# Causal convolution of q and k on TensorE: 128x128 diagonal matmuls against 32x32 diagonal blocks on sixteen tiles of the array

### What does this kernel compute?

```python
def causal_conv(x, w):
    S = x.shape[1]
    xp = jnp.pad(x, ((0, 0), (CONV_WIDTH - 1, 0), (0, 0)))
    y = w[0] * xp[:, 0:S]
    for j in range(1, CONV_WIDTH):
        y = y + w[j] * xp[:, j:j + S]
    return y

def hybrid_mixer(x, ...):
    u = x @ w_in                                    # (S, 1024) @ (1024, 2568)
    qk = silu(causal_conv(u[..., OFF_Q:OFF_V], w_conv))
    q = qk[..., :512]; k = qk[..., 512:] * 128 ** -0.5      # 4 heads x 128 each
    h = mlstm_chunkwise(q, k, v, i_pre, f_pre)      # matrix memory over the chunks
    y_m = sigmoid(u[..., OFF_O:OFF_P]) * head_norm(h)
    y_p = multiscale_pool(u[..., OFF_P:D_IN], w_pool, pool_scale)
    return jnp.concatenate([y_m, y_p], axis=-1) @ w_out

def squared_relu_mlp(x, w1, w2):
    return jnp.square(jax.nn.relu(x @ w1)) @ w2
```

### Which lines change?

The four tiles of q, and then of k, become one unit. A projection takes every fourth column of the weights (`c:512:4`), so that tile c holds channels 4p + c of partition p, and one group of 32 partitions then holds one head in all four tiles. The unit is convolved by 64 matmuls with 32x32 diagonal weights: for each tap j, each tile c and each head h, the block at rows 32h and columns 32c of the array adds into partitions 32c.. of the PSUM bank of head h. The unit's inputs `U[0]` and `U[1]` hold four tiles each; `U[1]` shares its memory with the pooling outputs `YP`. GpSimd builds the diagonals of a unit with one multiplication, and ScalarE does the four SiLUs in a row. The convolution weights are loaded and transposed at the start in the new order of channels, and the float32 identity is kept as a small copy.

```diff
+CONV = 2.4
 ...
         def proj(t):
             k = K("proj", t)
-            n = g * 8 + t - 2
-            c2 = None if n < 0 else ("conv", n // 32, n // 8 % 4, n % 8)
-            p.put("POOL", k, 3.3, c2 and c2 + ("PE",), before("halo", t, "POOL"))
-            p.pe("big", k, 8, 1, 8, c2 and c2 + ("PE",), xb)
-            ...
-            k = K("conv", t)
-            p.pe("small", k, 4, 1, 4, K("proj", t) + ("ACT",), K("proj", t) + ("POOL",), before("oo", 3, "PE"))
-            p.put("ACT", k, 0.6, k + ("PE",), table="silu", frees="bank")
+            u = t // 4
+            p.pe("big", k, 8, 1, 8, before("conv", u, "PE"), before("outp", 7, "PE") if u else None, xb)
+            p.put("ACT", k, 0.6, k + ("PE",), before("us", u, "POOL"), frees="bank")
+
+        def conv(u):
+            k = K("uh", u)
+            p.put("POOL", k, 1.6, before("conv", 1, "PE") if u == 0 else K("conv", 0) + ("PE",), ...)
+            p.put("POOL", K("us", u), 0.3, K("proj", 4 * u + 3) + ("ACT",), k + ("POOL",))
+            k = K("conv", u)
+            p.pe("small", k, 64, 4, 8, K("proj", 4 * u + 3) + ("ACT",), K("uh", u) + ("POOL",), before("oo", 3, "PE"), took=CONV)
+            p.put("ACT", k, 2.4, k + ("PE",), table="silu", frees="bank")
 ...
-        YP = sb("YP", [128, 4, 512], BF16)
+        YPU = sb("YPU", [128, 4, 516], BF16)
+        YP = YPU[:, :, 0:512]
-        UQ = [sb(f"UQ{i}", [128, 516], BF16) for i in range(2)]
-        DG = [sb(f"DG{i}", [128, 4, 128], BF16) for i in range(2)]
+        U = [sb("U0", [128, 4, 516], BF16), YPU]
+        DG = sb("DG", [128, 16, 32], BF16)
+        EYE = sb("EYE", [128, 32], BF16)
 ...
-                    for j in range(4):
-                        c = l * 32 + j * 8 + t
-                        ins = e.tensor_scalar(out=DG[t % 2][:, j, :], in0=IDENTB[:, :], scalar1=WCVT[:, c:c + 1], scalar2=None, op0=ALU.mult)
-                    ins.then_inc(pool_dg, 1)
+                    wc = WCVT[:, :].rearrange("p (c l j u) -> p l u c j", c=4, l=L, j=4)[:, l, u].unsqueeze(3).to_broadcast([128, 4, 4, 32])
+                    e.tensor_tensor(out=DG[:, :, :].rearrange("p (c j) x -> p c j x", j=4), in0=EYE[:, :].unsqueeze(1).unsqueeze(1).to_broadcast([128, 4, 4, 32]),
+                                    in1=wc, op=ALU.mult).then_inc(pool_dg, 1)
 ...
                     for k in range(8):
-                        ins = e.matmul(ps[:, :], lhsT=W[:, k, h * 128:(h + 1) * 128], rhs=XB[:, k, tok], start=k == 0, stop=k == 7)
+                        if kind == "proj":
+                            wk = W[:, k, c:512:4]
+                        else:
+                            wk = W[:, k, h * 128:(h + 1) * 128]
+                        ins = e.matmul(ps[:, :], lhsT=wk, rhs=XB[:, k, tok], start=k == 0, stop=k == 7)
 ...
                 elif kind == "conv":
-                    ps = bank(banks[0], act_silu, g * 8 + i + 1)
+                    u = i
+                    heads = [bank(banks[h], act_silu, g * 8 + 4 * u + h + 1) for h in range(4)]
+                    ...
                     for j in range(4):
-                        ins = e.matmul(ps[:, :], lhsT=DG[i % 2][:, j, :], rhs=UQ[i % 2][:, j:j + 512], start=j == 0, stop=j == 3)
-                    ins.then_inc(full[banks[0][0]], 1)
+                        for c in range(4):
+                            for h in range(4):
+                                r = slice(32 * h, 32 * h + 32)
+                                ins = e.matmul(heads[h][32 * c:32 * c + 32, :], lhsT=DG[r, 4 * c + j, :], rhs=U[u][r, c, j:j + 512],
+                                               start=j == 0, stop=j == 3, tile_position=(32 * h, 32 * c))
+                                if j == 3 and c == 3:
+                                    ins.then_inc(full[banks[h][0]], 1)
 ...
                     # ScalarE, pooling output
+                    done(q, "conv", l, s, 1)
+                    q.wait_ge(pool_halo, g * 2 + 2)
                     e.activation(out=YP[:, i, :], in_=ps[:, :], func=AF.Identity, scale=PRM2T[:, c:c + 1]).then_inc(act_yp, 1)
 ...
                 elif kind == "conv":
-                    dst = QT if i < 4 else KT
-                    e.activation(out=dst[:, i % 4, :], in_=ps[:, :], func=AF.Silu).then_inc(act_silu, 1)
+                    dst = KT if i else QT
+                    for h in range(4):
+                        ps = bank(banks[h])
+                        e.activation(out=dst[:, h, :], in_=ps[:, :], func=AF.Silu).then_inc(act_silu, 1)
```

More of the change, by code:

```diff
@@ L71, in put, with pe @@
         self.part[key + (eng,)] = [eng, key, took, after, table, frees]
-    def pe(self, line, key, mms, banks, units, *after, b=-1, size=512):
-        took = mms * (MM if size == 512 else 0.06 if size == 128 else 0.1)
+    def pe(self, line, key, mms, banks, units, *after, b=-1, size=512, took=None):
+        if took is None:
+            took = mms * (MM if size == 512 else 0.06 if size == 128 else 0.1)
         self.put("PE", key, took, *after)
@@ L161, in pool @@
             p.pe("small", k, 1, 1, 1, K("pool", i) + ("DVE",), before("outp", 7, "PE"))
-            p.put("ACT", k, 0.68, k + ("PE",), frees="bank")
+            p.put("ACT", k, 0.68, k + ("PE",), K("conv", 1) + ("PE",), K("us", 1) + ("POOL",), frees="bank")
         def proj(t):
             k = K("proj", t)
-            n = g * 8 + t - 2
-            c2 = None if n < 0 else ("conv", n // 32, n // 8 % 4, n % 8)
-            p.put("POOL", k, 3.3, c2 and c2 + ("PE",), before("halo", t, "POOL"))
-            p.pe("big", k, 8, 1, 8, c2 and c2 + ("PE",), xb)
-            p.put("ACT", k, 0.6, k + ("PE",), None if n < 0 else ("halo", n // 32, n // 8 % 4, n % 8, "POOL"), frees="bank")
-            p.put("POOL", K("halo", t), 0.25, k + ("ACT",), k + ("POOL",))
-            k = K("conv", t)
-            p.pe("small", k, 4, 1, 4, K("proj", t) + ("ACT",), K("proj", t) + ("POOL",), before("oo", 3, "PE"))
-            p.put("ACT", k, 0.6, k + ("PE",), table="silu", frees="bank")
+            u = t // 4
[3 more added lines that the diff above has]
+            k = K("uh", u)
+            p.put("POOL", k, 1.6, before("conv", 1, "PE") if u == 0 else K("conv", 0) + ("PE",), before("us", u, "POOL"), before("outp", 7, "PE") if u else None)
+            p.put("POOL", K("us", u), 0.3, K("proj", 4 * u + 3) + ("ACT",), k + ("POOL",))
+            k = K("conv", u)
+            p.pe("small", k, 64, 4, 8, K("proj", 4 * u + 3) + ("ACT",), K("uh", u) + ("POOL",), before("oo", 3, "PE"), took=CONV)
+            p.put("ACT", k, 2.4, k + ("PE",), table="silu", frees="bank")
         for t in range(8):
             proj(t)
+            if t % 4 == 3:
+                conv(t // 4)
         for i in range(4):
@@ L181, in work @@
             k = K("ktr", c)
-            p.pe("small", k, 4, 1, 1, K("conv", 7) + ("ACT",), back("dc", g, c, 2, "PE"), size=128)
+            p.pe("small", k, 4, 1, 1, K("conv", 1) + ("ACT",), back("dc", g, c, 2, "PE"), size=128)
             p.put("ACT", k, 0.6, k + ("PE",), frees="bank")
@@ L187, in work @@
             k = K("s", c)
-            p.pe("small", k, 4, 1, 1, K("conv", 7) + ("ACT",), back("oo", g, c, 2, "PE"), size=128)
+            p.pe("small", k, 4, 1, 1, K("conv", 1) + ("ACT",), back("oo", g, c, 2, "PE"), size=128)
             p.put("DVE", k, 0.7, k + ("PE",), frees="bank")
@@ L611, in build @@
         IDENTB = sb("IDENTB", [128, 128], BF16)
-        IDENTF = sb("IDENTF", [128, 128], F32)
+        ID16 = sb("ID16", [16, 16], F32)
         MASK = sb("MASK", [128, 128], BF16)
@@ L623, in build @@
         PRMS = H[:, 0, 0:512].bitcast(F32).rearrange("p (a c) -> p a c", c=128)
+        PRMC = H[:, 1, 0:1024].bitcast(F32)
         ONESF = LNG[:, 0:128]
+        IDENTF = LNG[:, 128:256]
         full = [sem(f"bank_full{i}") for i in range(8)]
@@ L735, in pool_program @@
             q.wait_ge(consts_made, 3)
-            for dst, op in ((IDENTF, ALU.is_equal), (IDENTB, ALU.is_equal), (MASK, ALU.is_ge)):
-                e.affine_select(out=dst[:], in_=ONESF, pattern=[[1, 128]], compare_op=op, fill=0.0, base=0,
+            for dst, op in ((IDENTF, ALU.is_equal), (IDENTB[:], ALU.is_equal), (MASK[:], ALU.is_ge)):
+                e.affine_select(out=dst, in_=ONESF, pattern=[[1, 128]], compare_op=op, fill=0.0, base=0,
                                 channel_multiplier=-1).then_inc(consts_made, 1)
             q.wait_ge(consts_made, 22)
+            for h in range(4):
+                e.tensor_copy(out=EYE[h * 32:(h + 1) * 32, :], in_=IDENTB[h * 32:(h + 1) * 32, h * 32:(h + 1) * 32]).then_inc(consts_made, 1)
+            e.tensor_copy(out=ID16[:, :], in_=IDENTF[0:16, 0:16]).then_inc(consts_made, 1)
+            q.wait_ge(consts_made, 27)
             for kind, l, s, i, b, banks in order["POOL"]:
@@ L758, in pool_program @@
                     fill_wp(l)
[L759 to L763, removed]
+                elif kind == "uh":
+                    u = i
+                    q.wait_ge(params_made, 2)
```

(82 more changed lines are left out.)

### What does the profiler show before the change?

How to read it: one execution, slowest core, us unless ns; L and a number is a source line. 1 busy time by engine, 2 the same in 40 slices (tenths; PEclk the granted TensorE clock), 3 DMA queues, 4 the chain that set the end, 5 groups by cost and what they waited for, 6 DMA issues and landing times.

```text
span 3051.7 us, 48212 instructions; the slowest of 8 cores (3029.3 to 3051.7 us)
## 1 busy us (share of the span) xinstructions
PE 2874.7 (94%) x14858; PEld 1370.2 (45%) x15154; DVE 1682.4 (55%) x3994; ACT 1124.6 (37%) x1785; POOL 803.8 (26%) x1378
## 2 busy tenths in 40 slices
PE   2799988999999999999999999999999999999996
PEld 1344443444444444444444444444444444444443
DVE  0446564755457463773737646466555646468336
ACT  1653534352433434243433424325333253422111
POOL 1442423341221313113141231312223132311001
PEclk8899999999999999999999999999999999999998
DMA  9479988885656766656657567685666666555643
GB/s 203 63 105 137 133 125 116 125 136 84 97 84 88 106 96 89 96 84 105 100 80 107 88 91 98 85 111 76 92 97 90 90 98 97 84 86 111 108 71 82
DMA packets 283505, 306.31 MB, mean 100 GB/s; under 512 B 12120, under 2 KB 274936, under 8 KB 283256
## 3 DMA queue, kind: packets, MB, share of 16 engines
q0 software_dynamic: 272512, 269.04, 62.9%
q1 hardware_dynamic: 10744, 34.17, 4.3%
HBM read 563.56 MB, written 8.65 MB: 188 GB/s over the span
## 4 chain that ended last, share of the span: by engine, by line
PE 79%; DMA 9%; DVE 6%; issue 4%; ACT 2%; POOL 1%; SPq 0%; DVEq 0%; ACTq 0%; another core or an unknown queue 0%; POOLq 0%
PE PS L1006 25%; PE PS L997 23%; PE PS L893 12%; PE PS L980 7%; DMA FR<-w_ff 4%; PE PS L923 4%; PE PS L935 3%; DMA gscr<-WS 2%; DMA FR<-w_in 1%; DMA GF<-gscr 1%; PE PS L989 1%; DVE LST L1322 1%; DVE XF L1337 1%; PE PS L880 1%; DVE YM L1297 1%
## 5 line engine op out<-in xcount | busy, mean ns | idle before, releaser
L1006 PE MATMUL PS<-FR,H 128*128 128x512 bf16 x4001 | 916.0, 380 | 19.3 <-DMA FR<-w_ff 11.0
L997 PE MATMUL PS<-XB,FR 128*128 128x512 bf16 x4000 | 924.7, 379 | 8.5 <-ACT H L1135 2.6
L1006 PEld LDWEIGHTS PS<-FR,H 128*128 128x128 bf16 x4096 | 397.1, 98 | 484.1 <-issue 22.0
L997 PEld LDWEIGHTS PS<-XB,FR 128*128 128x128 bf16 x4096 | 396.3, 98 | 469.1 <-issue 5.0
L1135 ACT ACTIVATE H<-PS 128x512 bf16<-128x512 f32 x512 | 304.6, 596 | 777.1 <-PE PS L997 768.4
L893 PE MATMUL PS<-XB,MR 128*128 128x512 bf16 x1933 | 462.4, 382 | 27.4 <-DMA MR<-w_in 24.4
L1346 DVE TENSOR_TENSOR H<-H 128x512 bf16<-128x512 bf16 x512 | 205.0, 423 | 468.2 <-ACT H L1135 467.4
L1359 DVE TENSOR_TENSOR XF<-XF,PS 128x512 f32<-128x512 f32 x384 | 256.1, 685 | 223.0 <-PE PS L1006 206.5
L774 POOL TENSOR_SCALAR DG<-IDENTB,WCVT 128x128 bf16<-128x128 bf16 x512 | 312.7, 624 | 0.0
L893 PEld LDWEIGHTS PS<-XB,MR 128*128 128x128 bf16 x1984 | 192.4, 98 | 252.1 <-issue 34.6
L751 POOL DMA_DIRECT2D FR<-w_ff x144 | 130.4, 906 | 618.3 <-PE PS L997 326.6
(11 more groups left out here) (131 smaller groups left out, 2473.8 us busy)
## 6 DMA issues: line engine op xcount, KB each, us to landing
FR<-w_ff POOLq DMA_DIRECT2D x144, 1024.0 KB, 11.7
MR<-w_in POOLq DMA_DIRECT2D x77, 1024.0 KB, 11.4
MR<-w_out POOLq DMA_DIRECT2D x32, 1024.0 KB, 11.5
XF<-x SPq DMA_DIRECT2D x16, 512.0 KB, 11.9
LNG<-ln_g SPq DMA_DIRECT2D x16, 512.0 KB, 9.0
LNB<-ln_b SPq DMA_DIRECT2D x16, 512.0 KB, 11.7
y<-XF SPq DMA_DIRECT2D x16, 512.0 KB, 2.7
FR<-w_in POOLq DMA_DIRECT2D x3, 1024.0 KB, 31.6
```

What stands on the lines that cost most here:

```text
L997: ins = e.matmul(ps[:, :], lhsT=W[:, k, (j % 4) * 128:(j % 4 + 1) * 128], rhs=XB[:, k, tok], start=k == 0, stop=k == 7)
L1006: ins = e.matmul(ps[:, :], lhsT=H[:, j, p:p + 128], rhs=W[:, j, :], start=j == 0, stop=j == 7)
```

### How long did it take before?

| | us |
|---|---|
| two timed runs | 3051.68 and 3591.17 |
| profiled execution, its own time | 3052.84 |
| its span (slowest core; all eight 3029.3 to 3051.7) | 3051.7 |
| TensorE (PE) busy | 2874.7 (94%) |
| VectorE (DVE) busy | 1682.4 (55%) |
| ScalarE (ACT) busy | 1124.6 (37%) |
| GpSimd (POOL) busy | 803.8 (26%) |
| convolution matmuls (L923), busy | 132.4 in 500 records |
| granted TensorE clock, mean of the eight cores | 0.984 to 0.987 |

### What happened to the run time?

Faster: a run takes 2.8% less time than it did.

The kernel is faster: the ratio of after to before is 0.9721 (95% interval 0.9695 to 0.9746). The median of all eleven runs of after is 2966.61 us, that of ten of before 3078.63 us. With the 3051.7 us on which the prediction was built, 0.9721 is 2966.6 us, 85 us less. A gain of over 2% had been given a chance of 0.12.

A forecast was written before the change was run, and what follows sets the result against it. TensorE, busy 94%, was taken to bound the kernel. Saving 35 us, less about 8 for layout changes and 7 in layer 0, left 20; with 4 for GpSimd, 3051.7 - 24 = 3028 us, range 2985 to 3065.

The forecast's parts named there:

- The bottleneck: Whole kernel: TensorE bounds it, busy 94% of the span, with 9 us idle in a 400 us stretch from 700 us on.
- The time of a unit: Convolution of four tiles: 2.4 us, between 0.9 and 3.6, in place of 3.5; saves 1.1 us on each of 32, 35 us.
- Switching the array's layout: TensorE, twice a unit: some tenths of a microsecond, about 8 us together, taken off the saving.
- Layer 0: First 500 us, transfers near full (DMA share 0.92): the quarter of the saving there is mostly lost, about 7 us.
- GpSimd: Diagonal building: most of its 313 us go, but it was only 26% busy; weight transfers issued sooner, 4 us at most.
- Banks and buffers: A unit holds four banks at once and pooling outputs wait for the k unit; a cost, no size, gaps mostly filled.
- The slower side: Convolution blocks do not overlap: 2048 at 0.216 us take 443 us, not 111; kernel about 3380 us; slower by over 2%: 0.12.

### Why the prediction had the direction right and the size wrong

The main cause of the gain: sixteen 32x32 blocks stream through TensorE's array at once, so four tiles hold TensorE for 1.16 us in place of 3.46 us, and TensorE was busy 94% of the span. That is 2.30 us x 32 units = 74 us of the 85. With the full matmuls put back and all else kept, the kernel took 3047.08 us against 2966.61, and the ratio to the kernel before went from 0.9721 to 0.995.

- **The bottleneck.** The prediction said that TensorE bounds the kernel and that its time counts one for one. That held: 74 us saved by the starts, 70 to 80 us measured with the full matmuls put back. The 9 us of idle time that it read from 700 to 1100 us are too many, since 40 matmuls of that stretch have no record; on the six cores that miss none it is 2 to 5 us.
- **The time of a unit: the step that failed.** A unit is four tiles of q or k, convolved by 64 small matmuls. The prediction bounded its time by 0.9 us if all sixteen blocks stream together and by 3.6 us if issue sets the pace, taking 56 ns a piece from eight transposes, and settled on 2.4 us. The measured 1.07 us, the gap behind the unit included, is near the streaming bound; with the gap at the entry it is 1.16. The transposes' 56 ns are no rate of issue: 128 columns at 512 columns in 0.216 us are 54 ns, so these were streaming as well. With three of the four taps cut to 128 columns the last 32 blocks of a unit started 8.3 ns apart, a seventh of the 56. The Trainium skill, TensorEngine Tiling (Array Packing), Instruction Overhead, gives each matmul about 60 cycles of overhead on this chip; at the full clock of 2.4 GHz that is an estimate of 25 ns each and 1.6 us for a unit if the blocks paid it one after the other, and the measured 8.3 ns says that here they do not. Mis-sized was the saving: 1.1 us a unit, or 27 us in all with the switches taken off, was forecast, and 2.30 us a unit or 74 us was measured with the switches in it. That is 47 us of the 61 that were missed.
- **Switching the array's layout.** About 8 us were set aside, an estimate with no row behind it. The gaps are 0.09 us ahead of a unit and 0.09 behind it, 6 us in 32 units: near enough. They are already inside the 1.16 us.
- **Layer 0.** The prediction gave up the quarter of the saving that falls in the first 500 us, since the transfers are near full there. This was wrong too, by its 7 us. With the full matmuls put back, the eighth unit, the last of layer 0, starts at 517.4 us in place of 502.4 (medians of the eight cores): 15.0 us later, and seven units at 2.30 us are 16.1. TensorE waited for the mixer's weights (`MR`) for 24.4 us before and for 24.4 us after, but of this only 3.2 and 2.7 us between 300 and 500 us; that stretch was hardly held by transfers.
- **GpSimd.** At most 4 us were given for its relief. With the diagonals built only once in the kernel before, its busy time fell from 804 to 499 us and the ratio was 1.0004 (0.9978 to 1.003). That agrees, though it excludes only a gain above some 7 us.
- **Banks and buffers.** The prediction feared that four banks at once and the shared memory of the k unit and the pooling outputs would cost a little. With full matmuls back, the new arrangement alone is 0.5% faster than before (ratio 0.995, interval 0.9924 to 0.9975), some 15 us. The traces place the lead in layer 0: against the kernel before, the first matmul of the MLP starts 1 us sooner with this arrangement, its 768th, at 754 us, 15 us sooner (medians of the eight cores), and the lead does not grow from there. Between 300 and 500 us TensorE waited 13 to 15 us on each core of the kernel before for results of ScalarE and VectorE (`XH`, `YM`, `HN`), one wait for `XH` alone being 7.9 us; with units of four tiles and full matmuls these waits are 3.0 us at most. They are as short with the scheduler told 1.1 us in place of 2.4, and TensorE's busy time in the stretch stays as low as before when only GpSimd's diagonals are dropped. Which part of the arrangement does this, the deeper buffers or the order of the steps that follows from them, was not isolated and stays open.
- **The slower side.** Blocks that do not overlap would have given 3380 us. Nothing of this came about, but the overlap hangs on the order: with the four taps of a block one behind the other and the head as the outermost loop a unit took 2.26 us and the kernel, in one run, 2993.65 us.

### What carries over to other kernels?

Before a measured time per instruction is used as a rate of issue, divide it by the columns it streams: if it scales with them it is streaming time, and says nothing of how fast smaller pieces can start. On a kernel whose TensorE is full, work with diagonal weights can run on all sixteen tiles in a third of the time of the full matmuls (1.16 us in place of 3.46 here), with successive instructions going to different tiles. Work taken from an engine with slack, here some 300 us of GpSimd, was worth 0.2% at most.

### What did the runs show of the hardware?

- 32x32 matmuls, each with its own weight load, started 3.3 ns apart in bursts of up to sixteen. In the last two steps of a unit with taps of 128 columns they started 8.3 ns apart, sixteen in 133 ns. With 512 columns a step of sixteen took 217 ns, the time of one full matmul. Only 128 and 512 columns were run.
- Four successive matmuls on one tile do not stop the stream: 64 of them in that order took 2.26 us, where one after the other on each tile, with nothing passing them, would take about 10 by the estimate made before the run.
- Changing between full matmuls and 32x32 blocks left gaps of 0.09 us each way.
- A weight load that takes every fourth bf16 column has a record of 113 ns in place of 98, hidden behind matmuls of 512 columns (1.73 us for eight either way).
